# Unsplit fp32 weights and activations in the second feed-forward stage of a two-layer decoder step

### Which function is being tuned?

```python
def swiglu(x, wg, wu, wd):
    return (jax.nn.silu(x @ wg) * (x @ wu)) @ wd

for layer in range(DEPTH):
    # layer 0: convolution module and forgetting attention; layer 1: short gated convolution and causal pooling
    ...
    xp = layer_norm(DEEPNORM_ALPHA * xp + mix_p, ln_mix_g[layer], ln_mix_b[layer])
    xs = layer_norm(DEEPNORM_ALPHA * xs + mix_s, ln_mix_g[layer], ln_mix_b[layer])
    xp = layer_norm(DEEPNORM_ALPHA * xp + swiglu(xp, w_ffn_gate[layer], w_ffn_up[layer], w_ffn_down[layer]),
                    ln_ffn_g[layer], ln_ffn_b[layer])
    xs = layer_norm(DEEPNORM_ALPHA * xs + swiglu(xs, w_ffn_gate[layer], w_ffn_up[layer], w_ffn_down[layer]),
                    ln_ffn_g[layer], ln_ffn_b[layer])
```

### What does the change do?

A switch per feed-forward stage, NATIVE = (False, True), leaves the first stage (index 0) as it was and turns the second (index 1) to plain products: no weight splits, activations from XA (written by norm 2 without a split), hidden activations in HN as one fp32 tile. SiLU reads its gate sum from PSUM, and one VectorE operation multiplies the up sum in PSUM with it; both banks are given free after it. Norm 3 reads one sum instead of two halves. `product` gets `along`, which interleaves the tiles of two products, as `split_product` has it.

```diff
+NATIVE = (False, True)
+SPLIT = [[FIRST[g] // HTL + n for n in range(NFOLD, 3 * NF * KT // HTL) if not NATIVE[i]] for i, g in enumerate((G_GU0, G_GU1))]
...
+        HN, _ = at("HN", o, [P, NF, N0])
         H2, o = at("H2", o, [P, NF, 2 * N0], F32R)
...
+        DIRECT = [l for l in range(len(NORMS)) if l % 2 or NATIVE[l // 2]]
...
             sums(2)
-            low(1)
+            if not NATIVE[1]:
+                low(1)
             centre(2)
...
-            def product(g, x, n, need=None, cols=None):
+            def product(g, x, n, need=None, along=1):
                 if g >= 4:
-                    pe.wait_ge(taken, before_in_bank(g) + 1)
-                for k in range(GROUPS[g][1]):
+                    pe.wait_ge(taken, before_in_bank(g + along - 1) + 1)
+                for k, g in [(k, g + a) for k in range(GROUPS[g][1]) for a in range(along)]:
...
                     m = pe.matmul(PS[:, bank(g), 0:n], weight(i), x(k), start=k == 0, stop=k == GROUPS[g][1] - 1)
-                m.then_inc(acc_done, 1)
+                    if k == GROUPS[g][1] - 1:
+                        m.then_inc(acc_done, 1)
...
             def ffn(i, g, n):                                     # TensorE
+                if NATIVE[i]:
+                    product(g + NFOLD, lambda k: XA[:, k, 0:n], n, lambda k: pe.wait_ge(*x_made(2 * i, k)), 2)
+                    for m in range(NFOLD + 2, 2 * NF):
+                        product(g + m, lambda k: XA[:, k, 0:n], n)
+                    summed(2 * i + 1, lambda k: HN[:, k, 0:n], lambda k: pe.wait_ge(h_ready, NF * i + k + 1))
+                    return
...
+                if NATIVE[i]:                                     # ScalarE
+                    for f in range(NF):
...
+                        if 2 * f < NFOLD:
+                            act.wait_ge(fold_ready, 2 * NFOLD * i + 2 * f + 1)
+                            act.activation(SL[:, f % 2, 0:n], FOLD[:, 2 * f, 0:n], ACT.Silu, bias=WGB[:, 2 * f, 1:2]).then_inc(silu_ready, 1)
+                        else:
+                            act.wait_ge(acc_done, g + 2 * f + 1)
+                            act.activation(SL[:, f % 2, 0:n], PS[:, bank(g + 2 * f), 0:n], ACT.Silu).then_inc(silu_ready, 1)
+                    return
...
             def norm(l, res):                                     # VectorE
...
-                    if l % 2:
+                    if l % 2 and not NATIVE[l // 2]:
                         first.then_inc(z_step, 1)
...
                         dve.tensor_tensor(z, z, sums[:, n:2 * n], ALU.add).then_inc(taken, 1)
                     else:
                         first.then_inc(taken, 1)
...
+                if NATIVE[i]:                                     # VectorE, ffn
+                    for f in range(NF):
+                        s_, hid = SL[:, f % 2, 0:n], HN[:, f, 0:n]
+                        dve.wait_ge(silu_ready, NF * i + f + 1)
...
+                        else:
+                            dve.wait_ge(acc_done, g + 2 * f + 2)
+                            dve.tensor_tensor(hid, PS[:, bank(g + 2 * f + 1), 0:n], s_, ALU.mult).then_inc(h_ready, 1)
+                            dve.wait_ge(h_ready, NF * i + f + 1)
+                            dve.sem_inc(taken, 2)
+                    return
```

More of the change, by code:

```diff
@@ L117, in before_in_bank @@
     return g - 4 if g < G_OUT0 else g - NACC
-SPLIT = [[FIRST[g] // HTL + n for n in range(NFOLD, 3 * NF * KT // HTL)] for g in (G_GU0, G_GU1)]
+NATIVE = (False, True)
+SPLIT = [[FIRST[g] // HTL + n for n in range(NFOLD, 3 * NF * KT // HTL) if not NATIVE[i]] for i, g in enumerate((G_GU0, G_GU1))]
 SPLIT_NO = {hf: n for n, hf in enumerate(SPLIT[0] + SPLIT[1])}
@@ L339, in prm @@
             return PRM[:, r:r + 1]
-        EARLY = ({4: (0,), 5: (1,), 6: (2,), 7: (3,)}, {3: (0,), 4: (1,), 5: (2,), 6: (3,)})
+        EARLY = tuple({} if native else e for native, e in zip(NATIVE, ({4: (0,), 5: (1,), 6: (2,), 7: (3,)}, {3: (0,), 4: (1,), 5: (2,), 6: (3,)})))
         EARLY_LOW = tuple({o + 1: hf for o, hf in e.items() if hf[0] < 3} for e in EARLY)
-        POOL_LOW = tuple(SPLIT_NO[half[3]] for half in SPLIT)
+        POOL_LOW = tuple(SPLIT_NO[half[3]] for half in SPLIT if half)
         def low_made(no):
@@ L400, in build @@
         block = ctx.enter_context(nc.Block())
-        COPIED = {g: n for n, g in enumerate(first + m for first in (G_GU0, G_GU1) for m in range(NFOLD, 2 * NF))}
+        COPIED = {g: n for n, g in enumerate(first + m for i, first in enumerate((G_GU0, G_GU1)) if not NATIVE[i] for m in range(NFOLD, 2 * NF))}
         def place(p):
@@ L443, in summed_up, with kept_before @@
             return 2 * (KT - 2) * l + 2 * (o - 1) + part + 1
+        DIRECT = [l for l in range(len(NORMS)) if l % 2 or NATIVE[l // 2]]
         def x_made(l, o):
-            by_dve = (o + 1) // 4
-            return (x_ready[1], 2 * (l // 2) + by_dve) if o % 4 == 3 else (x_ready[0], 6 * (l // 2) + o + 1 - by_dve)
+            by_dve, n = (o + 1) // 4, DIRECT.index(l)
+            return (x_ready[1], 2 * n + by_dve) if o % 4 == 3 else (x_ready[0], 6 * n + o + 1 - by_dve)
+        def kept_before(l):
+            return KT * sum(not native for native in NATIVE[:l // 2])
         NSTEP = HT * NSLOT
@@ L656, in _ @@
             sums(0)
-            low(0)
+            if not NATIVE[0]:
+                low(0)
             centre(0)
@@ L955, in summed @@
                 for o in range(KT):
-                    (split_product if l % 2 else product)(g + o, x, n, need if o == 0 else None)
+                    (split_product if l % 2 and not NATIVE[l // 2] else product)(g + o, x, n, need if o == 0 else None)
                 first_stats(l)
@@ L970, in ffn @@
             def ffn(i, g, n):
-                split_product(g + NFOLD, X2, n, lambda k: pe.wait_ge(x2_ready, KT * i + k + 1), 2)
+                if NATIVE[i]:
[4 more added lines that the diff above has]
+                    return
+                split_product(g + NFOLD, X2, n, lambda k: pe.wait_ge(x2_ready, kept_before(2 * i) + k + 1), 2)
                 for m in range(NFOLD + 2, 2 * NF):
@@ L1152, in norm @@
                 out = (XA, XB)[l % 2]
-                for o in range(KT) if l % 2 == 0 else (0, 1, 2, 4, 5, 6):
+                for o in (0, 1, 2, 4, 5, 6) if l in DIRECT else range(KT):
                     act.wait_ge(nrm_ready, KT * l + o + 1)
                     b = prm(shift + KT * layer + o)
-                    if l % 2:
+                    if l in DIRECT:
                         act.activation(out[:, o, 0:n], Z[:, o, 0:n], ACT.Identity, bias=b).then_inc(x_ready[0], 1)
@@ L1168, in copy_low @@
                     act.copy(LOWS[:, p % NACC, 0:n], PS[:, bank(p), n:2 * n]).then_inc(low_out, 1)
+                if NATIVE[i]:
+                    for f in range(NF):
+                        if NF * i + f >= 2:
+                            act.wait_ge(h_ready, NF * i + f - 1)
+                        if 2 * f < NFOLD:
[5 more added lines that the diff above has]
+                    return
                 late = SPLIT[i][sum(len(e) for e in EARLY[i].values()):HRING]
@@ L1439, in norm @@
                 g, n = NORMS[l]
-                if l % 2:
-                    dve.wait_ge(x_full, KT * (l // 2 + 1))
+                if l % 2 and not NATIVE[l // 2]:
+                    dve.wait_ge(x_full, kept_before(l) + KT)
                 for o in range(KT):
@@ L1445, in norm @@
                     first = dve.scalar_tensor_tensor(z, res(o), ALPHA, sums[:, 0:n], ALU.mult, ALU.add)
-                    if l % 2:
+                    if l % 2 and not NATIVE[l // 2]:
                         first.then_inc(z_step, 1)
-                        dve.wait_ge(z_step, KT * (l // 2) + o + 1)
+                        dve.wait_ge(z_step, kept_before(l) + o + 1)
                         dve.tensor_tensor(z, z, sums[:, n:2 * n], ALU.add).then_inc(taken, 1)
@@ L1488, in shifted_low @@
                 def shifted_low(o):
-                    dve.wait_ge(x2_hi, KT * layer + o + 1)
+                    dve.wait_ge(x2_hi, kept_before(l) + o + 1)
                     dve.scalar_tensor_tensor(X2[:, o, n:2 * n], Z[:, o, 0:n], prm(shift + KT * layer + o), X2[:, o, 0:n].bitcast(F32),
                                              ALU.add, ALU.subtract).then_inc(x2_ready, 1)
+                direct = l in DIRECT
                 for o in range(KT):
@@ L1498, in norm @@
                     dve.scalar_tensor_tensor(Z[:, o, 0:n], Z[:, o, 0:n], prm(gain + KT * layer + o), rs, ALU.mult, ALU.mult).then_inc(nrm_ready, 1)
-                    if l % 2 == 0:
+                    if not direct:
                         if o:
@@ L1522, in summed @@
                     dve.tensor_tensor(out, PS[:, bank(p), 0:n], LOWS[:, p % NACC, 0:n], ALU.add).then_inc(taken, 1)
+                if NATIVE[i]:
+                    for f in range(NF):
+                        s_, hid = SL[:, f % 2, 0:n], HN[:, f, 0:n]
```

(6 more changed lines are left out.)

### What does the profiler show before the change?

One profiled execution on the slowest core, in us unless ns is written; L12 is line 12 of the kernel. 1 busy time (PEld: TensorE's weight loads), 2 busy tenths in 40 slices (PEclk: granted clock), 3 DMA queues, 4 the chain that ended last, 5 costly groups with the idle time before them and its releaser, 6 DMA issues.

```text
span 557.7 us, 10994 instructions; the slowest of 8 cores (541.0 to 557.7 us)
## 1 busy us (share of the span) xinstructions
PE 526.0 (94%) x4387; PEld 497.3 (89%) x4387; DVE 364.3 (65%) x728; ACT 270.2 (48%) x559; POOL 124.7 (22%) x175
## 2 busy tenths in 40 slices
PE   4989999998699999999999999999999999999983
PEld 4979999998665557999999999999999999999982
DVE  0047886521668544399988866658547999885664
ACT  1035321233242334558878765621055888875452
POOL 4006888127163001520000001110052000001111
PEclk9989999999699999999999999999999999999997
DMA  8798012012342042767777765699886888884951
GB/s 245 238 317 266 12 70 79 2 26 70 83 165 87 2 167 68 247 230 275 249 279 244 283 232 204 227 324 303 270 290 206 302 296 266 273 289 159 181 199 40
DMA packets 17939, 108.24 MB, mean 194 GB/s; under 512 B 2716, under 2 KB 4108, under 8 KB 5728
## 3 DMA queue, kind: packets, MB, share of 16 engines
q1 hardware_dynamic: 16576, 104.45, 55.9%
q0 software_dynamic: 1312, 3.09, 2.1%
HBM read 106.04 MB, written 1.50 MB: 193 GB/s over the span
## 4 chain that ended last, share of the span: by engine, by line
PE 80%; DMA 8%; DVE 6%; issue 2%; POOL 1%; ACT 1%; SPq 0%; POOLq 0%; DVEq 0%; ACTq 0%
PE PS L704 28%; PE PS L689 15%; PE PS L705 11%; DMA RINGW<-in_w_stream 6%; PE PS L717 6%; PE PS L719 5%; PE PS L718 5%; PE PS L885 2%; PE PS L862 2%; DMA XCBRAW<-in_x_keys 1%; PE PS L875 1%; DVE Z L1498 1%; DVE RINGL L1214 1%; DVE MXS L1365 1%; POOL SUMS L644 1%
## 5 line engine op out<-in xcount | busy, mean ns | idle before, releaser
L1214 DVE TENSOR_TENSOR RINGL<-RINGW,WHI 128x1024 fp32r<-128x1024 f32 x122 | 148.3, 1227 | 33.0 <-ACT WHI L1122 33.0
L704 PE MATMUL PS<-X,WHI 128*128 128x302 f32 (+1 forms) x640 | 156.9, 339 | 0.1
L705 PE MATMUL PS<-X,RINGL 128*128 128x152 f32 (+1 forms) x640 | 147.7, 231 | 0.0
L1122 ACT CAST WHI<-RINGW 128x1024 fp32r<-128x1024 f32 x124 | 127.9, 1045 | 5.5 <-DMA RINGW<-in_w_stream 5.5
L705 PEld LDWEIGHTS PS<-X,RINGL 128*128 128x128 f32 x640 | 122.5, 191 | 0.0
L704 PEld LDWEIGHTS PS<-X,WHI 128*128 128x128 f32 x640 | 120.7, 189 | 0.3 <-DVE X L1490 0.2
L704 PE MATMUL PS<-H,WHI 128*128 128x302 f32 (+1 forms) x352 | 86.5, 339 | 1.8 <-DVE RINGL L1214 1.8
L705 PE MATMUL PS<-H,RINGL 128*128 128x152 f32 (+1 forms) x352 | 81.2, 231 | 0.0
L704 PEld LDWEIGHTS PS<-H,WHI 128*128 128x128 f32 x352 | 66.4, 189 | 2.3 <-DVE RINGL L1214 2.3
L705 PEld LDWEIGHTS PS<-H,RINGL 128*128 128x128 f32 x352 | 67.3, 191 | 0.0
L689 PE MATMUL PS<-XOWN,RINGW 128*128 128x181 f32 (+1 forms) x192 | 33.3, 340 | 10.3 <-DMA RINGW<-in_w_stream 10.3
(11 more groups left out here) (275 smaller groups left out, 1015.2 us busy)
## 6 DMA issues: line engine op xcount, KB each, us to landing
RINGW<-in_w_stream SPq DMA_DIRECT2D x88, 1024.0 KB, 6.0
XCARAW<-in_x_keys SPq DMA_DIRECT2D x2, 1064.0 KB, 9.9
XCBRAW<-in_x_keys SPq DMA_DIRECT2D x2, 1064.0 KB, 7.9
WKRAW<-in_w_k SPq DMA_DIRECT2D x2, 1024.0 KB, 17.8
WVRAW<-in_w_v SPq DMA_DIRECT2D x1, 1040.0 KB, 11.4
WVRAW<-in_w_v SPq DMA_DIRECT2D x2, 520.0 KB, 14.6
RINGW<-in_w_stream SPq DMA_DIRECT2D x2, 512.0 KB, 7.6
CST<-in_consts SPq DMA_DIRECT2D x1, 872.5 KB, 10.9
```

The source lines that it names most:

```text
L704: pe.matmul(PS[:, bank(g), 0:2 * n], WHI[:, no % HRING, i % HTL, :], x[:, k, 0:2 * n], start=k == 0, stop=False)
L705: m = pe.matmul(PS[:, bank(g), 0:n + n % 2], low_place(i // PT_)[:, i % PT_, :], x[:, k, 0:n + n % 2], start=False, stop=k == last)
L1122: act.copy(WHI[:, SPLIT_NO[hf] % HRING], raw_half(place, hf)).then_inc(w_hi, 1)
L1214: return dve.tensor_tensor(out, raw, hi.bitcast(F32), ALU.subtract)
```

### How long did it take before?

| | before |
|---|---|
| time, median of 3 runs | 558.7 us (557.19 to 559.23) |
| time of the profiled execution | 559.55 us |
| its span, slowest core (core 3) | 557.7 us |
| spans of the eight cores | 541.0 to 557.7 us |
| TensorE busy | 526.0 us (94%) |
| VectorE busy | 364.3 us (65%) |
| ScalarE busy | 270.2 us (48%) |
| GpSimd busy | 124.7 us (22%) |
| chain that ended last, by engine | PE 80%, DMA 8%, DVE 6% |

### What did the forecast say?

TensorE was taken to set the pace where the change acts. Pace 1.7, waits 2.2 and tail 0.3 sum to 4.2 us, from 558.7 to 554.5 us, range 550.5 to 558.5.

### Faster or slower?

The kernel now needs 1.2% less time.

The changed kernel takes 552.2 us (median of 6 runs) where the kernel before takes 559.0 us in the same comparison: a ratio of 0.9877, with a 95% interval of 0.9844 to 0.9911. On a second chip the pair was 551.8 and 559.8 us, ratio 0.9848 (0.9825 to 0.9872). The median of before was 558.7 us in the three runs ahead of the prediction; three more were made beside the changed kernel.

The account below looks back on a forecast made before the run.

Parts of the forecast that it names:

- TensorE's pace: Second stage's weight tiles: native 0.234 us against 0.2376 us for a split one, over 496 tiles 1.7 us, no more.
- The waits for weights: Down tiles: 2.3 us above unstalled pace; a native tile is used as it lands, so about 2.2 us comes back.
- casts, subtractions and copies are worth little by themselves: Second stage: VectorE and ScalarE run beside TensorE, so removing their casts, subtractions, copies and sums gains little by itself.
- The tail: End of the kernel: one 0.31 us VectorE operation per sum goes, the last one on the tail, for 0.3 us.
- longer waits as eight faster cores ask more of the weight stream: Second stage: weight waits grow some 6 us on the slowest core, ending at 562 us; chance of slower 0.07.
- a falling clock: Second stage: native multiplication holds TensorE 116 us in one stretch; a falling clock would also slow it; chance of slower 0.07.

### Why was the prediction right in direction and short in size?

The forecast was 554.5 us, 4.2 us less than 558.7; measured were 552.2 us, 6.8 us less than 559.0 (a ratio of 0.9877, interval 0.9844 to 0.9911). The main cause has two halves of like size. With the split products kept and only the weight splits removed (the products then read old contents of the weight tiles), the kernel took 555.7 of 559.8 us (ratio 0.9924); with the whole change, on the same chip, 551.8 us (0.9848). So the weight splits on VectorE, ScalarE and GpSimd cost about 4 us through the waits that they made on TensorE, and the split products and their sums of two halves about 4 us through TensorE's own time and the tail.

- *TensorE's pace, forecast 1.7 us.* The forecast said that a native fp32 tile takes TensorE slightly less than a split pair. Right in mechanism, too small. It was taken from native tiles of the convolution's input products, most with 138 columns, at 0.234 us. At 136 columns a native tile takes 74.1 us / 319.5 = 0.2319 us against 0.2376 us for the pair, and from the first gate and up tile to the last down tile the slowest core saves 1.7 + 0.2 + 0.8 = 2.7 us besides its waits (a core without waits takes 117.5 us before and 114.9 us after). With the splits put back beside native products the 320 tiles stayed at 74.1 us, and with the splits removed beside split products at 76.2 us: the pace belongs to the form of the product, and the split work beside it does not slow it.
- *The waits for weights, forecast 2.2 us.* The forecast said that TensorE waited in the down products for weights to land and be split, and that a native tile would be used at once. Right in mechanism, too large on the profiled cores: 2.4 us before, 1.2 us after, so 1.2 us. The cast and the subtractions are out of the path, as forecast, but a 1 MB block still landed 18.11 us after its issue and TensorE waited 0.9 us for it. Before, TensorE's longest wait, 1.36 us, began 1.0 us after the block had landed and ended behind the first of two subtractions, not behind both, as the forecast had it. With the splits put back beside native products, waits behind the subtraction returned, up to 4.4 us on one core, of which about 2.4 us were the cast and the subtraction and the rest a late block.
- *The statement that casts, subtractions and copies are worth little by themselves.* This is the step that failed. It counted them only behind a late block. They also sat in the norm ahead of the stage: four half blocks were split while GpSimd summed the norm's terms. A sum of 0.47 us lasted up to 1.4 us while VectorE subtracted, and ScalarE's casts, some of which waited for their block, made squares late. TensorE started the next products 1.1 to 2.4 us after the mixer's last one; after the change, 0.5 to 0.6 us. On the slowest cores that is 1.1 us, and the sum had no term for it. With only these four splits put back the longer step returned on every core.
- *The tail, forecast 0.3 us for the last VectorE addition.* 0.5 us was measured, 11.2 to 10.7 us.
- *The feared ways: longer waits as eight faster cores ask more of the weight stream, and a falling clock.* The waits did not grow (the down tiles stood 0 to 1.4 us above the pace without waits, 0 to 6.6 us before), and the clock did not fall in this stage on the slowest core: the granted clock is 1.00 from 418 us to 541 us.

The terms now add up: 2.7 + 1.2 + 1.1 + 0.5 = 5.5 us of the 6.1 us between the two spans. The rest is the 0.8 us by which the slowest core reached the stage earlier, less 0.2 us; nothing that the change touches lies there, and whether it is more than the spread between executions stays open.

In the run with only the early splits put back, a subtraction lasted from 402.27 to 403.49 us, and the sum that began at 402.43 us ended at 403.82 us, 0.33 us behind it, where a sum takes 0.47 us alone. A cast on ScalarE did not do this: the sum from 401.23 us, beside a cast from 401.05 to 402.08 us, took 0.43 us. The trace agrees in kind with the Trainium skill, page "SBUF — State Buffer", section "Who interferes with whom": it calls the pair of ports that VectorE and GpSimd share an exclusive lock, not a shared bandwidth.

### What carries over to other kernels?

Count a pair of reduced products against one native fp32 product by measured starts of the same width, not by columns: at 136 columns the pair took 0.238 us and the native one 0.232 us, and all the work that feeds the pair came on top. Work on engines that look idle enough is not free where another engine's short operations stand on the path: look for operations of one kind that last two or three times their usual time, and for what runs beside them. When an engine in front of the bottleneck is freed, look at the stage ahead of the changed one too.

### What did the runs show of the hardware?

A pair of fp32r products of 128 x 128 weights with 272 and 136 columns costs TensorE 0.238 to 0.239 us, and a pair with 136 columns each 0.2235 us, or 0.112 us a product. A third of the columns less took only 6% of the time off, so the columns set little of this pace; that the weight load sets it was not isolated.

The Trainium skill, page "TensorE: Matmul & The Clock Gate", section "LDWEIGHTS (loading the stationary operand)", gives P / 1.2 ns for a load of P columns, an estimate of 107 ns for 128. The 112 ns from product to product are near it, but the weight loads recorded in the same trace last 186 to 192 ns each, beside the products.

A wait for weights can cost more than itself. In the kernel with two products of 136 columns, core 0, the granted clock (first number behind POOL) fell from 1.00 to 0.50 (1.2 GHz) behind a stretch in which TensorE was busy for 0.98 of 2 us, and stayed there to the end of the products:

```profile
520.00:522.00 2.00, 2.00 (x20) 2.00 (x20) 0.59 (x2) 0.32 (x1) 0.86 (x2) 1.00 0.90 262
522.00:524.00 2.00, 0.98 (x9) 0.83 (x9) 0.00 (x0) 0.00 (x0) 0.00 (x0) 1.00 1.00 332
524.00:530.00 6.00, 6.00 (x35) 6.00 (x35) 0.59 (x2) 0.32 (x1) 0.90 (x2) 0.60 0.98 347
530.00:536.00 6.00, 6.00 (x30) 6.00 (x30) 0.00 (x0) 0.00 (x0) 0.00 (x0) 0.50 0.09 36
```

The down tiles took 49.9 us there and 39.1 us on a core without the wait, for a wait of 1.0 us. In the kernel before, on core 5, the granted clock was 0.50 from 522 to 528 us behind a wait of 2.8 us, and the down tiles took 48.1 us against 41.5 us. With only the weight splits removed, on the second chip, a wait of 1.4 us on core 7 was followed by 0.50 from 520 to 522 us, and they took 44.8 us against 41.6 us. Other waits left the clock at 1.00: one of 1.4 us in the kernel before (core 3), one of 0.9 us in the changed kernel (core 1), and one of 2.9 us with native products and the weight splits put back (core 3). What decides between the two was not tested.
